# A chunked recurrent scan on one core: how two of five levels of a triangular inverse form their first products

## The chip, the cores and the metric

One NeuronCore of a Trainium2 chip runs the whole program. The metric is device time in microseconds (us), median of three runs. Of the core's engines this case concerns TensorE (PE in the profile, its weight loads PEld), VectorE (DVE), ScalarE (ACT), GpSimd (POOL) and the queue that issues loads (SP).

## The reference, cut to what matters

The program is two layers of a recurrent network and a hybrid layer; the change lies in one stage of the second layer, `rwkv7_scan`. There a state matrix S of 64 x 64 per head is carried over 1024 steps, for 16 heads:

```
def step(S, inp):
    r_t, w_t, k_t, v_t, a_t, b_t = inp
    sa = jnp.einsum('bhvk,bhk->bhv', S, a_t)
    S = S * w_t[:, :, None, :] + sa[..., None] * b_t[:, :, None, :] + v_t[..., None] * k_t[:, :, None, :]
    y = jnp.einsum('bhvk,bhk->bhv', S, r_t)
    return S, y
```

The term `sa` makes a step depend on the one before inside a chunk, too. Taken over a chunk of 64 steps, that is a triangular system: the scores of a against b, below the diagonal, form a matrix N per head, and the chunk needs the inverse of (1 - N).

## The kernel before, in words

The stage `rwkv_scan` (from L2528) works in 16 chunks of 64 steps. The 16 heads lie as 8 tiles m of two halves e: half e of the 128 partitions belongs to head 2m+e. Instructions are written out by hand for each engine, in loops over periods n; the engines meet only through semaphores, and within an engine the order is that of the code.

The inverse X of a chunk grows by doubling. It starts with blocks of 2 and has five **levels** l = 0 to 4 that merge blocks of 2, 4, 8, 16 and 32 into blocks twice as large. One level of one chunk takes a **first product** W = N times X (`grow`, L2717; its right side is the transposed X, the tile XT), a copy of W out of PSUM into `Wt` (`w_out` on ACT, L2832), a **second product** of W and X (`spread`, L2730), an addition into X on DVE (`x_out`, L2984) and a transposition into XT for the next level (L2966). POOL forms N for the level by a mask (`level`, L2933) and starts a chunk's X (`begin`, L2920 and L2923).

A chunk doesn't run through its levels at once. A period n has five steps j = 0 to 4, and `STEPS` says which chunk and which level each serves: level 0 of chunk n, level 2 of chunk n-1, level 4 of chunk n-2, level 1 of chunk n, level 3 of chunk n-1. `inverse(w, x)` issues the first product of this step (w) and then the second product of the step before (x):

```
def inverse(w, x):
    if w is not None:
        grow(w)
    if x is not None:
        spread(x)
```

Between the steps PE has the rest of the scan: `state` and `out_of_scores` (L2772, L2791) between j=0 and j=1, `score` (L2690) between j=1 and j=2, `zed` (L2749, L2752) and, for even n, transpositions `in_time` (L2703) between j=2 and j=3, `out_of_state` (L2783) between j=3 and j=4, `u_step` (L2762) and, for odd or even n, `in_time` after j=4.

All of it is fp32, and each matmul shows as two weight loads and two matmul records in the trace. PE's 128 x 128 array is used in parts, by where the operands and the output lie. `grow` merges the two heads of a tile: contraction over all 128 rows, output on 64 columns, the moving side 2 x 32 columns wide, the rows of the other head being zeros in XT. That is 8 matmuls, and the output of the two heads lies side by side on the same 64 partitions:

```
mw = pe.matmul(part_of_two(paired[iw % 2][half(m % 2), :, m // 2, :], lw), NT[:, iw % NTS, m, :],
               part_of_two(XT[:, cw % TURNS, :, m, :], lw), start=True, stop=True)
```

so `w_out` needs four copies to bring each head's W to its own half. `spread` works on each head alone, 16 matmuls over 64 rows: head e reads from rows of half e and writes to half e, so it uses the two quarters of the array on the diagonal, (rows e, columns e). `state` and `out_of_scores` use 128 rows by 64 columns, `in_time` 64 by 128, `zed` and `out_of_state` the two diagonal quarters, `u_step` (rows e, columns 1-e) the two others, and `score` all four in turn, with 128 moving columns.

Of the kernel before, what the change touches and what calls it, by code (L numbers as in the profile page):

```python
# [9 lines left out]
DT = D // P  # L10
# [65 lines left out]
def build(nc, A, out, stop=None, start=None):  # L76
    fp32, r32 = mybir.dt.float32, mybir.dt.float32r
    ALU, ACT = mybir.AluOpType, mybir.ActivationFunctionType
    ds = bass.ds
    ctx = ExitStack()  # L80
    with ctx:
# [7 lines left out]
        def sig(name):  # L89
            if name not in signals:  # L90
                signals[name] = Signal(name, *semaphores.pop(0))
                made_in[-1].append(name)
            return signals[name]
# [69 lines left out]
        def after(name, n):  # L163

            s = sig(name)
            return s.sem, s.at(n)

        def tick(name, by=1):
            return sig(name).sem, by

        def passed(counts):
            for name, n in counts.items():
                sig(name).passed(n)
# [159 lines left out]
        class Operand:  # L333
# [32 lines left out]
            def sum(self, dve, m):  # L366
                dve.wait_ge(*after("x_sq", DT * self.z + m + 1))
                if m > 1:
                    dve.wait_ge(*after("sum_done", (DT - 1) * self.z + m - 1))
                dve.tensor_tensor(self.rms, self.rms, self.sq[m % len(self.sq)], ALU.add).then_inc(*tick("sum_done"))  # L370
# [2157 lines left out]
        def rwkv_scan(QD, pc, o, room):  # L2528
# [4 lines left out]
            NTS = 5  # L2533
            TURNS = 3
            smask, slevel, sfirst, seye, ops, rt, at = room.mask, room.level, room.first, room.eye, room.ops, room.rt, room.at
            G, BK, UV, XX, XT, Gx, NT, Wt, Z, S, grown = (room.G, room.BK, room.UV, room.XX, room.XT, room.Gx, room.NT, room.Wt, room.Z,
                                                           room.S, room.grown)
            bank = [ps[b // 2][:, b % 2, :] for b in range(8)]
            eight = [b.rearrange("p (m t) -> p m t", m=DT) for b in bank]
# [3 lines left out]
            TURNED = {"B": BT, "K": KT, "V": VT}  # L2543
            STEPS = ((0, 0), (1, 2), (2, 4), (0, 1), (1, 3))
            LAG = {l: back for back, l in STEPS}

            def half(e):
                return slice(e * HEAD, (e + 1) * HEAD)
# [4 lines left out]
            def part(t, l, b):  # L2553

                return t.rearrange("p m (g b c) -> p (m g) b c", b=2, c=2 << l)[:, :, b, :]

            def part_of_tile(t, l, b):
                return t.rearrange("p (g b c) -> p g b c", b=2, c=2 << l)[:, :, b, :]

            def part_of_two(t, l):  # L2560

                return t.rearrange("p e (g b c) -> p e g b c", b=2, c=2 << l)[:, :, :, 0, :]

            def chunk(n):
                return 0 <= n < NC

            def step(n, j):

                c, l = n - STEPS[j][0], STEPS[j][1]
                return (c, l) if chunk(c) else None  # L2570
# [6 lines left out]
            order, turned_order = {}, {}  # L2577
            for n in PERIODS:
                for j in range(5):
                    if step(n, j) is not None:  # L2580
                        order[step(n, j)] = len(order)
                        if STEPS[j][1] < LEVELS - 1:
                            turned_order[step(n, j)] = len(turned_order)

            def turned_in(n, j):

                if n % 2 == 0 and chunk(n):
                    return {2: (n // 2, "B"), 4: (n // 2, "V")}.get(j)
                if n % 2 == 1 and chunk(n + 1):
                    return {4: (n // 2 + 1, "K")}.get(j)  # L2590
# [51 lines left out]
            with nc.Block() as block:  # L2642
# [30 lines left out]
                def _(pe):  # L2673
# [33 lines left out]
                    def grow(w):  # L2707

                        cw, lw = w
                        iw = order[w]  # L2710
                        if lw == 0:
                            pe.wait_ge(*after("sc_turned", 2 * cw + 2))
                        else:
                            pe.wait_ge(*after("sc_XT", 2 * turned_order[cw, lw - 1] + 2))
                        pe.wait_ge(*after("sc_NT", iw + 1))
                        for m in range(DT):
                            mw = pe.matmul(part_of_two(paired[iw % 2][half(m % 2), :, m // 2, :], lw), NT[:, iw % NTS, m, :],  # L2717
                                           part_of_two(XT[:, cw % TURNS, :, m, :], lw), start=True, stop=True)
                        mw.then_inc(*tick("pe_W"))

                    def spread(x):

                        cx, lx = x
                        ix = order[x]
                        pe.wait_ge(*after("sc_W", 4 * ix + 4))
                        if ix >= 2:
                            pe.wait_ge(*after("sc_XX", ix - 1))
                        for m in range(DT):
                            for e in range(2):
                                mx = pe.matmul(part_of_tile(eight[2 + ix % 2][half(e), m, :], lx, 1), Wt[lx][half(e), m, :],  # L2730
                                               part_of_tile(XX[half(e), cx % 4, m, :], lx, 1), start=True, stop=True)
                        mx.then_inc(*tick("pe_XX"))

                    def inverse(w, x):
                        if w is not None:
                            grow(w)
                        if x is not None:
                            spread(x)

                    def zed(n):  # L2740
                        a = n % 2
# [79 lines left out]
                def _(act):  # L2821
                    def w_out(w):
                        if w is None:
                            return
                        c, l = w
                        i = order[w]
                        act.wait_ge(*after("pe_W", i + 1))
                        if c == 0:
                            act.wait_ge(*after("sc_zero", l + 1))
                        for q in range(2):  # L2830
                            for e in range(2):
                                act.activation(part_of_two(Wt[l][half(e), q:DT:2, :], l), part_of_two(paired[i % 2][half(q), e, :, :], l),  # L2832
                                               ACT.Copy).then_inc(*tick("sc_W"))
# [69 lines left out]
                def _(pl):  # L2903
# [4 lines left out]
                    def begin(n):  # L2908
# [6 lines left out]
                        else:  # L2915
                            pl.wait_ge(*after("sc_NT", max(i for (c, l), i in order.items() if c + LAG[l] < n) + 1))
                        for e in range(2):
# [107 lines left out]
            passed({n: 16 * (PAIRS - 1) for n in ("ops_in_ar", "ops_in_bk", "ops_in_v")})  # L3025
            passed({f"ring_{b}": sum(incs[b::RING]) for b in range(RING)})
            passed({n: len(order) for n in ("pe_W", "pe_XX", "sc_NT", "sc_XX")})
            passed({"sc_W": 4 * len(order), "sc_clear": 1})
            passed({n: NC for n in ("sc_eye_added", "pe_Z", "pe_U", "pe_ys", "pe_y", "sc_S")})
            passed({"pe_S": NC - 1})  # L3030

# [705 lines left out]
        def second_layer():  # L3737
            with ExitStack() as c:
                with ExitStack() as c2:
                    o = sb("rw_o", [P, DT, T], fp32, c2)  # L3740
                    rwkv_scan(QD, pc, o, rooms[0])
# [402 lines left out]
```

## Time and profile before

| | |
|---|---|
| median of 3 runs | 3699.8 us (3696.8 to 3702.39) |
| the profiled execution, its own time | 3701.82 us |
| its span in the trace | 3700.0 us |
| mean granted TensorE clock | 0.978 |
| PE / PEld busy, share of the span | 95% / 77% |
| DVE / ACT / POOL busy, share of the span | 69% / 42% / 33% |
| first and last `grow` (L2717), us from the start | 1609.4 to 1910.5 |

The span is what the trace covers; the time of an execution is a little longer. PE busy counts a matmul from its start to its modelled end, so matmuls that overlap in the array hide each other; the starts of the weight loads (PEld) tell more exactly when an instruction went. In a row of the timeline, equal neighbours are merged into one with their count: its duration reaches from the first start to the last end.

### The profile page before, as it was taken

The page shows a single profiled execution, that of the slowest core. Times are in us where ns is not written, and L with a number is a line of the kernel's source. Part 1 is how long each engine was busy: PE and PEld are TensorE (multiplying, and loading weights), DVE is VectorE, ACT ScalarE, POOL GpSimd, SP SyncE. Part 2 cuts the span into 40 slices and gives each one's busy share as a digit, 9 for nine tenths or more (in the row PEclk, how much of TensorE's full clock was granted, in tenths as well). Part 3 has the DMA queues.
Part 4 walks back from the last instruction along what each step waited for, and adds up shares of the span by engine and source line. Part 5 has one row for each costly group of instructions (what it writes and reads, how often), then busy time and mean ns, then how long its engine had stood idle before and what let it go on. Part 6 is the DMA issues. An engine that isn't in the chain of part 4 may idle for free. (4 is left out here: it accounts for less than half of the span.)

```text
span 3700.0 us, 52938 instructions
## 1 busy us (share of the span) xinstructions
PE 3505.0 (95%) x22404; PEld 2857.0 (77%) x22404; DVE 2538.4 (69%) x2268; ACT 1550.6 (42%) x1832; POOL 1205.4 (33%) x560
## 2 busy tenths in 40 slices
PE   8999999999999998979998999999998999998896
PEld 6778788887877776668876788887876888887775
DVE  5563767578866875867766676678867888884422
ACT  5563533334443336856655433334444222224212
POOL 1125444545532211245533444545531000000221
PEclk9999999999999999979999999999999999999998
DMA  2112123344313243853323123354312222223322
GB/s 102 41 51 66 55 97 111 103 174 148 106 60 106 70 138 105 248 173 95 112 71 114 60 91 111 103 185 137 113 54 99 88 83 89 89 74 117 129 68 108
DMA packets 218026, 383.16 MB, mean 104 GB/s; under 512 B 16576, under 2 KB 119104, under 8 KB 213824
## 3 DMA queue, kind: packets, MB, share of 16 engines
q1 hardware_dynamic: 171328, 302.05, 25.2%
q10 hardware_dynamic: 46464, 77.74, 5.9%
q8 instruction: 178, 2.92, 0.3%
q14 instruction: 56, 0.46, 0.0%
HBM read 275.40 MB, written 103.81 MB: 102 GB/s over the span
## 5 line engine op out<-in xcount | busy, mean ns | idle before, releaser
L270 POOL TENSOR_TENSOR wlo2A<-wraw2A,whi2A 128x1024 fp32r<-128x1024 f32 (+1 forms) x5 | 11.0, 2194 | 565.0 <-ACT whi2A L260 565.0
L3642 DVE SCALAR_TENSOR_TENSOR H<-hy_cu,par,H 128x1024 f32<-128x1024 f32 x120 | 153.4, 1278 | 0.1
L270 POOL TENSOR_TENSOR wlo1C<-fast_raw,whi1C 128x1024 fp32r<-128x1024 f32 (+1 forms) x40 | 111.0, 2775 | 113.8 <-ACT whi1C L260 113.8
L270 POOL TENSOR_TENSOR wlo0B<-fast_raw,whi0B 128x1024 fp32r<-128x1024 f32 (+1 forms) x40 | 112.1, 2802 | 106.0 <-ACT whi0B L260 106.0
L270 POOL TENSOR_TENSOR wlo1A<-fast_raw,whi1A 128x1024 fp32r<-128x1024 f32 (+1 forms) x40 | 111.5, 2787 | 105.6 <-ACT whi1A L260 105.6
L270 POOL TENSOR_TENSOR wlo0A<-fast_raw,whi0A 128x1024 fp32r<-128x1024 f32 (+1 forms) x40 | 111.6, 2791 | 103.5 <-ACT whi0A L260 103.5
L270 POOL TENSOR_TENSOR wlo1B<-fast_raw,whi1B 128x1024 fp32r<-128x1024 f32 (+1 forms) x39 | 108.0, 2770 | 113.5 <-ACT whi1B L260 113.5
L3642 DVE SCALAR_TENSOR_TENSOR hy_odd<-hy_cu,par,hy_odd 128x1024 f32<-128x1024 f32 x112 | 143.1, 1278 | 0.1
L1008 DVE TENSOR_TENSOR fast_xl<-fast_xr,fast_xh 128x2048 fp32r<-128x2048 f32 (+1 forms) x42 | 127.7, 3063 | 21.3 <-ACT fast_xh L849 21.3
L270 POOL TENSOR_TENSOR wlo0C<-fast_raw,whi0C 128x1024 fp32r<-128x1024 f32 (+1 forms) x39 | 108.1, 2771 | 104.0 <-ACT whi0C L260 103.9
L943 DVE TENSOR_TENSOR fast_g<-fast_g,flow_rms 128x1024 f32<-128x1024 f32 x44 | 128.9, 2930 | 1.5
L2966 DVE STREAM_TRANSPOSE sc_XT<-sc_XX 64x512 f32<-64x512 f32 x160 | 113.0, 706 | 20.6 <-POOL sc_XX L2923 15.8
L2832 ACT ACTIVATE sc_Wt<-psA 64x128 f32<-64x128 f32 x320 | 87.7, 274 | 60.3 <-PE psA L2717 53.6
L2730 PE MATMUL psB<-sc_XX,sc_Wt 64*64 64x32 f32 x2560 | 96.1, 226 | 9.0 <-ACT sc_Wt L2832 4.5
L835 ACT ACTIVATE fast_g<-fast_g 128x1024 f32<-128x1024 f32 x44 | 46.6, 1060 | 127.4 <-DVE fast_g L943 127.4
L2730 PEld LDWEIGHTS psB<-sc_XX,sc_Wt 64*64 64x64 f32 x2560 | 86.9, 141 | 16.4 <-issue 6.0
L270 POOL TENSOR_TENSOR wlo0C<-wraw0A,whi0C 128x1024 fp32r<-128x1024 f32 (+1 forms) x16 | 39.5, 2469 | 168.3 <-ACT whi0C L260 168.3
L270 POOL TENSOR_TENSOR wlo0A<-wraw0A,whi0A 128x1024 fp32r<-128x1024 f32 (+2 forms) x15 | 33.7, 2245 | 171.0 <-ACT whi0A L260 170.9
L2984 DVE TENSOR_TENSOR sc_XX<-psB,sc_XX 128x256 f32<-128x256 f32 x80 | 33.9, 423 | 72.1 <-PE psB L2730 71.8
L2456 DVE SCALAR_TENSOR_TENSOR flow_rms<-flow_rms,hawk_room_b 128x1024 f32<-128x1024 f32 x10 | 12.3, 1226 | 98.1 <-ACT flow_rms L2294 98.1
L849 ACT ACTIVATE fast_xh<-fast_xr 128x2048 fp32r<-128x2048 f32 (+1 forms) x42 | 74.0, 1763 | 11.2 <-DMA fast_xr<-ffn_x 11.2
L2920 POOL TENSOR_TENSOR sc_XX<-sc_G,sc_first 64x512 f32<-64x512 f32 x32 | 40.6, 1267 | 117.0 <-DVE sc_G L2960 115.7
(1553 smaller groups left out, 11594.5 us busy)
## 6 DMA issues: line engine op xcount, KB each, us to landing
fast_raw<-ffn_in_dram SPq DMA_DIRECT2D x88, 512.0 KB, 3.9
fast_xr<-ffn_x SPq DMA_DIRECT2D x28, 1024.0 KB, 6.0
fast_raw<-ffn_out_dram SPq DMA_DIRECT2D x32, 512.0 KB, 3.7
sc_ops<-rw_arbkv SPq DMA_DIRECT2D x14, 1024.0 KB, 5.8
wraw1A<-hybrid_in_dram SPq DMA_DIRECT2D x24, 512.0 KB, 3.5
wraw1B<-hybrid_in_dram SPq DMA_DIRECT2D x24, 512.0 KB, 3.5
ffn_x<-fast_g ACTq DMA_DIRECT2D x22, 512.0 KB, 3.2
ffn_x<-fast_e ACTq DMA_DIRECT2D x22, 512.0 KB, 2.8
```

What stands on the lines that cost most here:

```text
L270: eng.tensor_tensor(self.slot(wlo, n), self.raw[n], self.slot(whi, n).bitcast(fp32), ALU.subtract)\
L835: act.activation(g[:, :, z, :], g[:, :, z, :], ACT.Silu).then_inc(*tick("q_silu"))
L849: act.activation(part(hx, v, i), part(lr, v, i), ACT.Copy).then_inc(*tick("x7_hi"))
L943: dve.tensor_tensor(g[:, :, h, :], g[:, :, h, :], wide(h), ALU.mult).then_inc(*tick("q_g"))
L1008: dve.tensor_tensor(part(lx, v, i), part(lr, v, i), part(hx, v, i).bitcast(fp32), ALU.subtract)\
L2456: dve.scalar_tensor_tensor(out=e, in0=e, scalar=1.0, in1=tz, op0=ALU.add, op1=ALU.mult)\
L2730: mx = pe.matmul(part_of_tile(eight[2 + ix % 2][half(e), m, :], lx, 1), Wt[lx][half(e), m, :], part_of_tile(XX[half(e), cx % 4, m, :], lx, ...
L2832: act.activation(part_of_two(Wt[l][half(e), q:DT:2, :], l), part_of_two(paired[i % 2][half(q), e, :, :], l), ACT.Copy).then_inc(*tick("sc_W"))
L2920: pl.tensor_tensor(XX[half(e), n % 4, :, :], G[half(1 - e), n % 4, e, :, 0:CHUNK], by_m(sfirst[:, :])[half(1 - e), :, :], ALU.mult).then_i ...
L2966: dve.transpose(XT[half(1 - e), n % TURNS, e, :, :].rearrange("p m t -> p (m t)"), XX[half(e), n % 4, :, :].rearrange("p m t -> p (m t)")) ...
L2984: dve.tensor_tensor(mine, part(eight[2 + k % 2], l, 1), mine, ALU.add).then_inc(*tick("sc_XX"))
L3642: op = dve.scalar_tensor_tensor(out=acc, in0=c[:, j:j + T], scalar=w, in1=acc, op0=ALU.mult, op1=ALU.add)
```

## The change

`NARROW = (1, 2)` names two levels whose first products are no longer merged. For these, `grow` only waits, and the product is issued as 16 matmuls over 64 rows, head e on (rows 1-e, columns e). They are issued inside `spread`, the second product of the step before (which belongs to another chunk): for each m two of the narrow first products, then two second products. Where there is no second product in that step, `alone` issues them by themselves. The output of head e lies on half e at once, so `w_out` takes one copy of 128 partitions in place of four of 64. Levels 0, 3 and 4 stay merged. The semaphore count of the copies (`pieces`, `copied`) follows.

```
+            NARROW = (1, 2)
...
+            pieces = [1 if l in NARROW else 4 for c, l in order]
+
+            def copied(i):
+                return sum(pieces[:i + 1])
...
                         pe.wait_ge(*after("sc_NT", iw + 1))
+                        if lw in NARROW:
+                            return
                         for m in range(DT):
                             mw = pe.matmul(part_of_two(paired[iw % 2][half(m % 2), :, m // 2, :], lw), NT[:, iw % NTS, m, :],
                                            part_of_two(XT[:, cw % TURNS, :, m, :], lw), start=True, stop=True)
                         mw.then_inc(*tick("pe_W"))
 
-                    def spread(x):
+                    def spread(x, w=None):
 
                         cx, lx = x
                         ix = order[x]
-                        pe.wait_ge(*after("sc_W", 4 * ix + 4))
+                        pe.wait_ge(*after("sc_W", copied(ix)))
                         if ix >= 2:
                             pe.wait_ge(*after("sc_XX", ix - 1))
+                        narrow = w is not None and w[1] in NARROW
+                        if narrow:
+                            cw, lw = w
+                            iw = order[w]
                         for m in range(DT):
+                            if narrow:
+                                for e in range(2):
+                                    mw = pe.matmul(part_of_tile(eight[iw % 2][half(e), m, :], lw, 0), NT[half(1 - e), iw % NTS, m, :],
+                                                   part_of_tile(XT[half(1 - e), cw % TURNS, e, m, :], lw, 0), start=True, stop=True)
+                                if m == DT - 1:
+                                    mw.then_inc(*tick("pe_W"))
                             for e in range(2):
                                 mx = pe.matmul(part_of_tile(eight[2 + ix % 2][half(e), m, :], lx, 1), Wt[lx][half(e), m, :],
                                                part_of_tile(XX[half(e), cx % 4, m, :], lx, 1), start=True, stop=True)
                         mx.then_inc(*tick("pe_XX"))
...
                         if x is not None:
-                            spread(x)
+                            spread(x, w)
+                        elif w is not None and w[1] in NARROW:
+                            alone(w)
...
+                        if l in NARROW:
+                            act.activation(part(Wt[l][:, :, :], l, 0), part(eight[i % 2], l, 0), ACT.Copy).then_inc(*tick("sc_W"))
+                            return
                         for q in range(2):
                             for e in range(2):
```

The first place is PE's queue at step j=1 of a period, between `out_of_scores` and `score`. `sc_Wt_332` and `sc_Wt_334` are the copies of W for levels 0 and 2; a row gives line, output, inputs, form and count. Before:

```order
L2772 MATMUL psD<-sc_UV,sc_BK 64x64 x16
L2791 MATMUL psC<-sc_G,sc_UV 64x64 x16
L2717 MATMUL psA<-sc_XT,sc_NT 64x2x4x8 x8
L2730 MATMUL psB<-sc_XX,sc_Wt_332 64x16x2 x16
L2690 MATMUL psC<-sc_ops 64x128 x16
```

The same place now; its third and fourth row follow each other eight times, of which one is shown:

```order
L2801 MATMUL psD<-sc_UV,sc_BK 64x64 x16
L2820 MATMUL psC<-sc_G,sc_UV 64x64 x16
L2743 MATMUL psA<-sc_XT,sc_NT 64x4x8 x2
L2748 MATMUL psB<-sc_XX,sc_Wt_332 64x16x2 x2
L2696 MATMUL psC<-sc_ops 64x128 x16
```

Eight first products over 128 rows ahead of sixteen second ones have become sixteen over 64 rows, two by two between the second ones.

The second place is ACT's queue over a period, from the copy of level 2 (j=1) to the copy of level 3 (j=4); `sc_Wt_333` is level 1. Before:

```order
L2832 ACTIVATE sc_Wt_334<-psA 64x4x4x8 x4
L2832 ACTIVATE sc_Wt_336<-psA 64x4x32 x4
L2856 ACTIVATE sc_Z<-psC 128x512
L2832 ACTIVATE sc_Wt_333<-psA 64x4x8x4 x4
L2842 ACTIVATE sc_Gy<-sc_G 64x512 x2
```

And now:

```order
L2860 ACTIVATE sc_Wt_334<-psA 128x32x8
L2864 ACTIVATE sc_Wt_336<-psA 64x4x32 x4
L2888 ACTIVATE sc_Z<-psC 128x512
L2860 ACTIVATE sc_Wt_333<-psA 128x64x4
L2874 ACTIVATE sc_Gy<-sc_G 64x512 x2
```

The copies of levels 1 and 2 have shrunk from four to one each; the order of the rest is the same.

## Rows read from the trace of the kernel before

**Rows 1.** The page's first part: busy us, share of the span, instructions.
```profile
PE 3505.0 (95%) x22404; PEld 2857.0 (77%) x22404; DVE 2538.4 (69%) x2268; ACT 1550.6 (42%) x1832; POOL 1205.4 (33%) x560
```
**Rows 2.** Windows, steady part of the scan: stretch, us, busy (count) by engine, clock.
```profile
1659.73:1896.34 236.61, 220.20 (x6660) 206.33 (x6656) 173.28 (x280) 152.78 (x396) 126.27 (x101) 0.99 0.32 92
```
**Rows 3.** Waits of PEld, same stretch: total us, times, longest.
```profile
PEld psB L2730 <- issue: 6.0, 6, 1.9
...
PEld psB L2730 <- ACT sc_Wt L2832: 1.1, 1, 1.1
```
**Rows 4.** Timeline of PEld, step j=3, odd n: start us, duration us, instruction, count.
```profile
1780.16 0.20 PEld L2752 LDWEIGHTS psD<-sc_S,sc_at 64*64 64x64 f32 x4
1780.43 0.55 PEld L2717 LDWEIGHTS psA<-sc_XT,sc_NT 128*64 128x64 f32 x16
1781.04 1.01 PEld L2730 LDWEIGHTS psB<-sc_XX,sc_Wt 64*64 64x64 f32 x32
1781.97 1.02 PEld L2783 LDWEIGHTS psC<-sc_rt,sc_S 64*64 64x64 f32 x32
```
**Rows 5.** Timeline of PEld, step j=3, even n, after transpositions.
```profile
1797.10 0.14 PEld L2703 LDWEIGHTS psD<-sc_eye,sc_ops 64*128 64x128 f32 x1
1797.31 0.55 PEld L2717 LDWEIGHTS psA<-sc_XT,sc_NT 128*64 128x64 f32 x16
```
**Rows 6.** Timeline of PEld, step j=1 and the score behind it.
```profile
1788.72 1.02 PEld L2791 LDWEIGHTS psC<-sc_G,sc_UV 128*64 128x64 f32 x32
1789.66 0.55 PEld L2717 LDWEIGHTS psA<-sc_XT,sc_NT 128*64 128x64 f32 x16
1790.28 0.95 PEld L2730 LDWEIGHTS psB<-sc_XX,sc_Wt 64*64 64x64 f32 x30
...
1791.93 1.00 PEld L2690 LDWEIGHTS psD<-sc_ops 64*64 64x64 f32 x32
```
**Rows 7.** Timeline of PEld where a second product (L2730) meets u_step (L2762).
```profile
1784.40 0.14 PEld L2762 LDWEIGHTS psD<-sc_Z,sc_XX 64*64 64x64 f32 x2
1784.42 0.14 PEld L2730 LDWEIGHTS psB<-sc_XX,sc_Wt 64*64 64x64 f32 x2
1784.46 0.14 PEld L2762 LDWEIGHTS psD<-sc_Z,sc_XX 64*64 64x64 f32 x2
1784.48 0.14 PEld L2730 LDWEIGHTS psB<-sc_XX,sc_Wt 64*64 64x64 f32 x2
```
**Rows 8.** Timeline of PEld behind the scan: fp32 matmuls with 512 moving columns.
```profile
1921.09 0.19 PEld L3083 LDWEIGHTS psD<-rw_o,const 128*128 128x128 f32 x1 [0.24 <-issue]
1921.52 0.19 PEld L3083 LDWEIGHTS psD<-rw_o,const 128*128 128x128 f32 x1 [0.24 <-issue]
```
**Rows 9.** Groups by line and form, the scan: count, busy us, mean ns.
```profile
L2832 ACT ACTIVATE sc_Wt<-psA 64x128 f32<-64x128 f32 x320 | 87.7, 274 | 60.3 <-PE psA L2717 53.6
...
L2856 ACT ACTIVATE sc_Z<-psC 128x512 f32<-128x512 f32 x10 | 6.0, 598 | 18.8 <-PE psC L2752 18.8
```
**Rows 10.** Timeline of ACT, the copies of W around rows 6.
```profile
1787.47 1.22 ACT L2832 ACTIVATE sc_Wt<-psA 64x128 f32<-64x128 f32 x4
```
**Rows 11.** Timeline of DVE and of PEld, where VectorE's chain is closest to PE.
```profile
1749.55 0.42 DVE L2984 TENSOR_TENSOR sc_XX<-psB,sc_XX 128x256 f32<-128x256 f32 x1
...
1751.38 0.65 DVE L2991 COPY sc_UV<-psC 64x512 f32<-64x512 f32 x1
...
1752.17 1.01 PEld L2772 LDWEIGHTS psC<-sc_UV,sc_BK 128*64 128x64 f32 x32
```
**Rows 12.** Timeline of ACT and PEld, start of the scan.
```profile
1624.88 1.21 ACT L2832 ACTIVATE sc_Wt<-psA 64x128 f32<-64x128 f32 x4 [1.48 <-PE psA L2717]
...
1625.65 0.94 PEld L2717 LDWEIGHTS psA<-sc_XT,sc_NT 128*64 128x64 f32 x16 [1.00 <-DVE sc_XT L2966]
1626.71 1.47 PEld L2730 LDWEIGHTS psB<-sc_XX,sc_Wt 64*64 64x64 f32 x26
```
**Rows 13.** Timeline, last periods: a second product that waits for ACT.
```profile
1886.21 1.01 PEld L2730 LDWEIGHTS psB<-sc_XX,sc_Wt 64*64 64x64 f32 x32 [1.12 <-ACT sc_Wt L2832]
```

More of the change, by code:

```diff
@@ L2732, in spread, with alone @@
                         mx.then_inc(*tick("pe_XX"))
+                    def alone(w):
+                        cw, lw = w
+                        iw = order[w]
+                        for m in range(DT):
+                            for e in range(2):
+                                mw = pe.matmul(part_of_tile(eight[iw % 2][half(e), m, :], lw, 0), NT[half(1 - e), iw % NTS, m, :],
+                                               part_of_tile(XT[half(1 - e), cw % TURNS, e, m, :], lw, 0), start=True, stop=True)
+                        mw.then_inc(*tick("pe_W"))
                     def inverse(w, x):
@@ L3027, in rwkv_scan @@
             passed({n: len(order) for n in ("pe_W", "pe_XX", "sc_NT", "sc_XX")})
-            passed({"sc_W": 4 * len(order), "sc_clear": 1})
+            passed({"sc_W": sum(pieces), "sc_clear": 1})
             passed({n: NC for n in ("sc_eye_added", "pe_Z", "pe_U", "pe_ys", "pe_y", "sc_S")})
```

## The prediction, made before the changed kernel ran

> **What bounds the kernel now.** I read the page's first part, then the scan by windows, then PE's waits, then the timeline of PE's weight loads. PE is busy 95% of the span [rows 1]. Over the steady part of the scan, 1659.7 to 1896.3 us, it is busy 220 of 236.6 us at a granted clock of 0.99, against 173 for DVE, 153 for ACT and 126 for POOL [rows 2]. In its waits there almost nothing comes from another engine: one wait for ACT of 1.1 us; the larger ones are "issue", in which PE waits for nothing that the profile shows [rows 3]. So the stage is bound by how fast PE takes its matmuls, and the timeline must say what one costs.
>
> A second product: its 32 loads start at 1781.04, `out_of_state` follows at 1781.97, so 0.93 us or 29 ns a load. A first product takes 16 loads and 0.61 us until the next group (1780.43 to 1781.04) [rows 4]; at 29 ns it would be 0.46, and 0.15 goes where PE passes from 128 x 64 to 64 x 64. On the way in it is the same: four loads from 1780.16 put the next one at 1780.28, and it comes at 1780.43 [rows 4], 0.15 later; behind transpositions the first product is late by as much (1797.10 to 1797.31, where they stand 0.06 apart) [rows 5]. Behind `out_of_scores`, of the same shape, there is no such gap: 1788.72 plus 0.93 is 1789.65, and it comes at 1789.66 [rows 6].
>
> **Is 29 ns a floor of PE, or of a quarter of the array?** The sum hangs on this. A second product uses two quarters, the diagonal ones; `u_step` uses the two others. Where they meet, both advance at once: pairs of loads of `u_step` start at 1784.40 and .46, those of the second product between them at 1784.42 and .48 [rows 7]. Each stream keeps its own step of 0.06 us for two loads, the one that a second product has alone, so four go in the time of two, some 14.5 ns a load. The score says the same at length. Behind the scan an fp32 matmul record with 512 columns takes 0.43 us [rows 8], 0.84 ns a column, so one with 128 holds its place 0.107 us; yet 32 loads of the score go in 1.00 us, first start to last end [rows 6]; less 0.13 for the last one itself that is 28 ns from start to start. Four are under way at once, on four quarters, issued as the change issues its own: two off the diagonal, then two on it.
>
> The Trainium skill has a rule against this: "TensorE: Matmul & The Clock Gate", section "Wait — 56ns, not 53.3ns?", states that starts of matmuls never come closer than about 25 ns. By it the 64 loads of a mixed step would take 1.6 us or more and the change would lose; the row where both streams run shows 14.5 ns, though over eight loads only, and I follow the row.
>
> **The change, part by part.**
>
> *A narrow step.* It now issues 32 first and 32 second loads on four quarters. Bounds: 0.93 us, if the quarters run side by side, and 64 x 0.029 = 1.86, if a load costs 29 ns wherever it goes. I take 0.93, as the meeting [rows 7] has the same shapes and the same quarters. Step j=1, behind `out_of_scores`: before 0.62 (1789.66 to 1790.28) + 0.93 = 1.55 [rows 6]; after, a switch of 0.15 going in and 0.93, so 1.08: minus 0.47. Step j=3, odd n, behind `zed`: before 0.15 + 0.61 + 0.93 = 1.69; after 0.93, as no switch is left: minus 0.76. Even n, behind transpositions: one switch stays, minus 0.61. In full periods j=1 comes 12 times (n = 3 to 14), j=3 seven times odd and seven times even (n = 2 to 15): 5.6 + 5.3 + 4.3 = 15.2 us less on PE.
>
> *What may be late next.* A chain outside PE runs nearly as long as a period: score, DVE's masking, POOL's start of the next chunk, DVE's transposition, the addition behind j=4, its transposition, the copy of U, `state`. Step j=1 lies in this chain and shortens it too; step j=3 does not, so its gain can't exceed the slack between the chain and PE. I looked for that slack in each period from 1659 to 1896, as DVE's idle time ahead of the addition plus the time from the copy's end to `state`. In the closest one the addition at 1749.55 follows without idle time, the copy ends at 1752.03 and `state` starts at 1752.17: 0.14 [rows 11]. In one other it is 0.7, elsewhere over 1. Lost: about 0.7 us in all. What is late next, then, is U from DVE, in periods without an issue wait.
>
> *The copies.* Four of 64x128 at 274 ns become one of 128x256; between 274 and 598 ns for 512 columns [rows 9] that is about 0.38 us, so some 0.7 us less per narrow step on an engine that waits for PE. I count nothing: PE's work covers it. W comes no later: the last narrow load is due 0.9 us after the step's start instead of 0.41, the copy is shorter by more.
>
> *The new wait.* The narrow products now stand behind the wait for the copy of the step before. In the steady part this is past: the copy of j=0 ends at 1788.69 [rows 10], and the narrow step begins no earlier than 1789.8. Nothing. The later semaphore `pe_W` is also waited for by POOL, five steps on, whose busy time is half the stretch [rows 2]; nothing. DVE waits for it at level 4 alone, which stays as it was. SP's loads hang on semaphores of other groups.
>
> *More instructions.* 256 more matmuls are 512 more loads. PEld is idle 30.3 us over 6656 loads [rows 2], 4.5 ns each, switches among them: plus 0 to 2.3, I take 1.2.
>
> *Ends of the stage.* At the start a first product goes at 1625.65 and the second of the other chunk at 1626.71; ACT has finished the copies that the latter needs at 1624.88 + 1.21 = 1626.09 [rows 12], and then both can begin together: 0.6 less, and I count as much for the next period: minus 1.2. Near the end a second product waits 1.12 us for ACT [rows 13], behind four copies of level 2 that become one: minus 0.8. Where a narrow product is alone (three times) I count nothing.
>
> Sum: -15.2 + 0.7 + 1.2 - 1.2 - 0.8 = **-15.3 us**. The profiled execution took 3701.8 us, hence 3686.5; the median of the runs is 2 us lower than that execution, so I predict **3684.5 us** against 3699.8, 0.41% less.
>
> **Rivals.**
>
> *Loads go at 29 ns all the same (slower).* A mixed step takes 1.86 us if PE can't keep four quarters fed over 64 loads in a row; in the trace it does so for eight narrow loads, and at length only with wide ones. Then j=1 costs 0.15 + 1.86 - 1.55 = +0.46, j=3 +0.17 (odd) and +0.32 (even): 5.5 + 1.2 + 2.2 = 8.9; the start loses 1 rather than gains; with 1.2 for the instructions +11 us, 3711. It decides from about 22 ns a load (1.4 us a step), where j=1 breaks even. Against it stand rows 7 and the score. Chance 0.12.
>
> *The chain over DVE and POOL binds every period (a smaller gain).* If j=3 gives nothing and only j=1, the ends and the instructions count: -5.6 - 2.0 + 1.2 = -6.4, 3693.4. For it: without issue waits the slack is near 0.14 [rows 11], and a period made shorter by PE is closer to the chain throughout. Against it: all but two periods showed 1 us or more. Chance 0.13.
>
> *The copy comes too late for the narrow step*, so that the change trades one wait for another: the 1.1 us above speak against it; a late copy of 0.5 us in each of 28 steps would eat 14 us and leave no change. Chance 0.05.
>
> **How the numbers follow.** Forecast 0.70, the others as given. A measurement of this kernel can tell some 0.2%, 7.4 us, from no change. The forecast's own spread is 4 us (the step at 0.93 to 1.05, the slack, the instructions, the clock at the start, runs that spread over 5.6 us), 3677 to 3692, so nearly all of it is faster by more than that; of the second rival 0.4. Faster 0.70 x 0.96 + 0.05 = 0.72; slower 0.11, the first rival less a little; the rest, 0.17, no change. The range, 3677 to 3698, holds the forecast and the second rival.
>
> **What would show it.** Right: in the profile after, the mixed step's narrow and second loads start about 14.5 ns apart, and the step runs some 1 us from its first load to the next group; the steady part is about 14 us shorter; ACT's copies of levels 1 and 2 are 32 of about 0.4 us; where PE now waits for another engine, it is for U from DVE at `state`. Wrong: a mixed step of 1.5 us or more, or PE waiting before the narrow loads for ACT in most periods.

## The result, and the profile after

The changed kernel takes **3714.2 us** (five runs, 3705.3 to 3719.5) against 3699.8: ratio 1.0039, 95% interval 1.0022 to 1.0056. It is slower by 0.4%, on the other side of what was forecast and outside the range. The profiled execution has a span of 3712.4 us; behind the scan the two kernels take the same (1780.7 us before, 1779.7 after).

The page's first part, and the window from the first to the 14th `state`, to be held against [rows 1, 2]:

```profile
PE 3510.2 (95%) x22916; PEld 2860.3 (77%) x22916; DVE 2536.3 (68%) x2268; ACT 1529.5 (41%) x1736; POOL 1206.4 (32%) x560
```
```profile
1663.00:1909.90 246.90, 222.12 (x7076) 205.85 (x7072) 171.94 (x280) 135.18 (x319) 126.16 (x102) 0.94 0.31 89
```

The steady part takes 246.9 us instead of 236.6, with 416 more weight loads; its granted clock is 0.94 where it was 0.99, and PE's busy share fell from 93% to 90%. Yet the mixed step does what was forecast. Timeline of PEld, step j=1 of an even period (start, duration, instruction; the rows left out repeat the pairs every 0.058 us):

```profile
1797.46 0.14 PEld L2743 LDWEIGHTS psA<-sc_XT,sc_NT 64*64 64x64 f32 x2
1797.47 0.14 PEld L2748 LDWEIGHTS psB<-sc_XX,sc_Wt 64*64 64x64 f32 x2
1797.51 0.14 PEld L2743 LDWEIGHTS psA<-sc_XT,sc_NT 64*64 64x64 f32 x2
...
1798.34 0.14 PEld L2748 LDWEIGHTS psB<-sc_XX,sc_Wt 64*64 64x64 f32 x2
1798.76 0.89 PEld L2696 LDWEIGHTS psC<-sc_ops 64*64 64x64 f32 x32 [0.28 <-issue]
```

Its 64 loads start within 0.89 us, some 14 ns apart: four quarters run side by side at length. ACT's copies of levels 1 and 2 are 32 of 384 ns, where 0.38 us was expected (groups by line and form):

```profile
L2860 ACT ACTIVATE sc_Wt<-psA 128x256 f32<-128x256 f32 x32 | 12.3, 384 | 30.8 <-PE psA L2743 19.1 <-PE psA L2757 11.1
```

The time comes back as waits of PE for nothing that the profile shows. Waits of PEld in the steady part (total us, times, longest), to be held against [rows 3]:

```profile
PEld psB L2748 <- issue: 14.5, 13, 3.0
PEld psA L2725 <- issue: 3.1, 12, 1.1
PEld psC L2696 <- issue: 2.4, 7, 0.5
PEld psA L2743 <- issue: 2.2, 3, 1.0
```

The mixed steps (L2748 and L2743) hold most of it, where the largest row was 6.0 us before; the score's row (L2696) is in part a wait of another kind, below.

**Where in the instruction stream they lie.** I numbered all of PE's records by their start. In the kernel before, the 18 long gaps between loads that count as stalls below stand at the same number modulo 256, give or take two; in the changed kernel 26 do. One DMA queue, named `instruction`, moves packets of 16 KB. DMA of 1660 to 1896 us, changed kernel (queue and kind: packets, MB, share of 16 engines):

```profile
q8 instruction: 54, 0.88, 1.6%
```

54 packets in a stretch in which PE passes some 54 blocks of 256 instructions: PE's code comes from memory in blocks of 256, and it stops where the next has not come. The trace's records of these packets bear it out. All 26 stalls of the changed kernel end 2.3 to 3.2 us behind the start of such a packet, all 18 of the kernel before 2.4 to 2.8. The packet takes 1.1 us (median) with loads or without; what the loads move is its start. In the changed kernel it starts 1.2 us (median) behind PE's entry into the block ahead where the loads keep the DMA engines less than 10% busy in between (36 blocks), and 2.5 to 3.7 us behind it ahead of the five longest stalls, where they keep them three quarters busy or more.

The windows from one such place to the next (length in us, busy and count of PE, PEld, DVE, ACT, POOL, clock, share of the DMA engines, GB/s) show what a block takes; waits are instructions too, but not counted here, and what reaches over an edge counts twice, so 256 show as some 250 to 270:

```profile
1793.50:1797.59 4.09, 4.08 (x125) 3.84 (x127) 2.25 (x5) 3.18 (x8) 2.56 (x3) 1.00 0.03 8
1797.59:1801.17 3.58, 3.36 (x134) 2.97 (x135) 3.46 (x6) 1.31 (x3) 0.00 (x0) 1.00 0.03 7
1801.17:1806.38 5.21, 4.33 (x125) 4.01 (x124) 3.81 (x7) 1.69 (x5) 2.90 (x3) 1.00 0.63 201
1806.38:1812.67 6.30, 3.34 (x126) 3.15 (x127) 1.84 (x3) 4.96 (x11) 4.33 (x4) 1.00 0.56 173
1812.67:1818.54 5.87, 5.86 (x125) 5.50 (x126) 3.05 (x6) 3.03 (x8) 2.73 (x3) 0.65 0.32 90
```

In the block from 1806.38 PE is busy 3.34 of 6.30 us. In the kernel before, the blocks of the steady part with a DMA share below 0.1 take 4.10 us in the mean (22 blocks), those at 0.5 or more 5.00 (13); after, 3.92 (22) and 4.85 (13). What moves there are the scan's own loads (`ops`, `at`, `rt`, 512 to 1024 KB each).

**The clock.** The last row above is at 0.65: the granted clock falls to its lower level, 1.2 GHz, behind a long stall. The longest half-speed stretch, cut at the stall and at the clock's edges:

```profile
1843.00:1846.60 3.60, 3.56 (x124) 3.42 (x125) 2.90 (x5) 0.87 (x2) 2.28 (x2) 1.00 0.88 288
1846.60:1849.02 2.42, 0.22 (x14) 0.11 (x8) 0.00 (x0) 0.00 (x0) 1.51 (x2) 0.89 0.50 93
1849.02:1854.94 5.92, 5.92 (x126) 5.68 (x127) 1.84 (x3) 4.57 (x10) 3.02 (x3) 0.50 0.42 143
1854.94:1858.80 3.86, 3.86 (x70) 3.51 (x66) 2.41 (x4) 1.42 (x5) 3.17 (x3) 0.51 0.03 7
1858.80:1860.80 2.00, 2.00 (x70) 1.96 (x70) 1.08 (x2) 1.90 (x5) 0.00 (x0) 1.00 0.85 237
```

PE stands for 2.4 us amid a mixed step while loads move, and then runs 9.8 us at half speed. The steady part has five such falls, 30.7 us in all, each behind a stall of 1.8 to 3.2 us; before, it had one, 6.8 us, behind a stall of 1.6. Not every long stall brings one: in the kernel before two of 2.3 and 2.1 us did not.

**A wait that I had overlooked.** In the timeline above the score (L2696) starts 0.4 us behind the last load of the mixed step, at no end of a block. ACT at that time:

```profile
1796.70 0.59 ACT L2881 ACTIVATE sc_BK<-psC 64x512 f32<-64x512 f32 x1 [0.37 <-PE psD L2801]
1797.32 0.59 ACT L2881 ACTIVATE sc_BK<-psD 64x512 f32<-64x512 f32 x1
1797.94 0.60 ACT L2897 ACTIVATE rw_o<-psC 128x512 f32<-128x512 f32 x1
```

The score's first bank (psC) is the one that holds y, and `y_out` (L2897) copies it only from 1797.94 to 1798.54, behind two copies of the transposed K. With a step of 1.55 us ahead of the score this was past; with one of 1.08 it is not.

**The account of the steady part.** Every gap from one weight load to the next falls into one class: up to 0.12 us (the array's own pace), 0.12 to 0.4 (switches of shape and short waits), over 0.4 at a block's end (stalls), over 0.4 elsewhere (waits for other engines and banks). In us, before and after, of one execution each: pace 177.8 at full and 5.4 at half clock, after 156.5 and 24.7; short gaps 31.4 and 30.4; stalls 19.2 (18 of them) and 28.6 (26); other waits 2.9 and 6.8, of which eight at the score take 3.6, where there was none before. With the half-clock pace counted at half, the array saves 180.5 - 168.9 = 11.6, the lower clock costs 9.7, stalls 9.4, other waits 3.9, and short gaps give 1.0: +10.4 in all, and 10.3 is what the stretch grew.

### The profile page after: what moved, and what is told of

Same layout as the page of the kernel before. It is cut to its first block and busy times, and to the rows that moved or that the text cites. A ratio compares the mean times of both kernels' runs of the same rounds, so it can differ in the third digit from the quotient of the medians.

```text
span 3712.4 us, 53866 instructions
## 1 busy us (share of the span) xinstructions
PE 3510.2 (95%) x22916; PEld 2860.3 (77%) x22916; DVE 2536.3 (68%) x2268; ACT 1529.5 (41%) x1736; POOL 1206.4 (32%) x560
## 5 line engine op out<-in xcount | busy, mean ns | idle before, releaser
L2748 PE MATMUL psB<-sc_XX,sc_Wt 64*64 64x32 f32 x2560 | 100.1, 229 | 13.9 <-issue 11.4
L2748 PEld LDWEIGHTS psB<-sc_XX,sc_Wt 64*64 64x64 f32 x2560 | 90.3, 145 | 20.7 <-issue 14.5
L2864 ACT ACTIVATE sc_Wt<-psA 64x128 f32<-64x128 f32 x192 | 52.9, 275 | 54.7 <-PE psA L2725 50.6
```

## Experiments

Three theories were tried. **S**: TensorE is bound by the supply of its instructions, and 64 more per chunk cost what the quarters save; later, **S1**: the scan's loads lengthen the supply, **S2**: they don't. **W**: the gain goes to the bank wait and the chain over DVE and POOL. **C**: the packed steps themselves let the clock fall. Each was timed beside the kernel before on the same chip, whose median was 3697.4 to 3703.3 us; compare ratios. The account of the steady part of each profile, in the classes above (us):

| kernel | median, ratio to before (95%) | steady | pace full + half clock | stalls | other |
|---|---|---|---|---|---|
| before | 3699.8 | 236.6 | 177.8 + 5.4 | 19.2 (18) | 2.9 |
| changed | 3714.2, 1.0039 (1.0022 to 1.0056) | 246.9 | 156.5 + 24.7 | 28.6 (26) | 6.8 |
| 1 no narrow products | 3687.6, 0.9958 (0.9945 to 0.9971) | 223.3 | 165.5 + 8.2 | 11.0 (9) | 10.0 |
| 2 before, 64 more | 3716.1, 1.0037 (1.0024 to 1.0049) | 242.3 | 176.5 + 8.9 | 20.8 (16) | 2.6 |
| 3 before, 64 fewer | 3721.8, 1.0055 (1.0041 to 1.0069) | 246.8 | 199.1 + 5.1 | 5.2 (5) | 0.4 |
| 4 changed, 64 fewer | 3715.8, 1.0040 (1.0025 to 1.0054) | 251.0 | 182.5 + 14.3 | 14.2 (12) | 5.4 |
| 5 before, few loads | 3682.7, 0.9954 (0.9941 to 0.9967) | 220.4 | 181.0 + 0 | 1.7 (3) | 7.8 |
| 6 changed, few loads | 3689.2, 0.9969 (0.9958 to 0.9980) | 225.2 | 170.2 + 0 | 14.4 (20) | 10.2 |
| 7 changed, spaced loads | 3698.9, 0.9996 (0.9986 to 1.0005) | 233.1 | 170.4 + 0 | 27.8 (33) | 5.5 |
| 8 before, spaced loads | 3692.5, 0.9977 (0.9968 to 0.9986) | 228.9 | 180.9 + 0 | 10.1 (15) | 5.6 |
| 9 as 7, y copied earlier | 3694.9, 0.9995 (0.9985 to 1.0005) | 229.9 | 170.7 + 0 | 25.7 (30) | 4.7 |
| 10 spaced, level 1 narrow | 3691.4, 0.9982 (0.9972 to 0.9992) | 225.5 | 176.1 + 0 | 15.4 (17) | 5.1 |
| 11 spaced, level 2 narrow | 3690.3, 0.9979 (0.9970 to 0.9988) | 227.7 | 175.0 + 0 | 12.7 (16) | 6.4 |
| 12 changed, not mixed | 3709.3, 1.0014 (1.0004 to 1.0024) | 243.3 | 179.8 + 14.3 | 18.2 (19) | 0.9 |

**1. The narrow products left out.**

```diff
 for m in range(DT):
-    if narrow:
-        for e in range(2):
-            mw = pe.matmul(part_of_tile(eight[iw % 2][half(e), m, :], lw, 0), ...
-        if m == DT - 1:
-            mw.then_inc(*tick("pe_W"))
     for e in range(2):
         mx = pe.matmul(...)
+        if narrow and m == DT - 1 and e == 0:
+            mx.then_inc(*tick("pe_W"))
```

> The changed kernel with the narrow first products left out wherever a second product runs beside them (their results are missing, so levels 1 and 2 use stale numbers); every wait and every other instruction stays. TensorE gets 128 instructions fewer per chunk (32 weight loads and 32 matmuls per narrow step). Theory S (supply: TensorE's instructions come in blocks of 256, some 4.1 us apart in the stalls of both traces, and 64 more per chunk cost more than the array time that the quarters save): 128 x 16 ns x 14 chunks = up to 29 us less than the changed kernel, 3685 to 3700 us, with half of its stalls gone. Theory W (the gain is lost to a wait for a PSUM bank at the score and to the chain over VectorE and GpSimd): the mixed step takes 0.93 us with or without its narrow half, so 3710 to 3716. Theory C (the granted clock falls because of the packed steps): a step with less in it gives the clock no more reason to stay up, 3712 or more.

Measured 3687.6, 0.42% under before: the products that lie on quarters idle anyhow cost about 30 us. That is S; W, by which the step would have taken as long, falls. C's forecast fails too, but the packing itself went with the products, so it is number 6 that tests C.

**2. The kernel before with 64 instructions more per chunk.**

```diff
+                        idle = w is not None and w[1] in (1, 2)
                         for m in range(DT):
+                            if idle:
+                                e = m % 2
+                                pe.matmul(part_of_tile(eight[ix % 2][half(e), m, :], lx, 0), Wt[lx][half(1 - e), m, :],
+                                          part_of_tile(XX[half(1 - e), cx % 4, m, :], lx, 1), start=True, stop=True)
                             for e in range(2):
```

> The kernel before, with eight products added to the second product of the two narrow steps, on the two quarters that stand idle there, into a free bank that nobody reads: 64 instructions more per chunk on TensorE, as many as the change adds, and nothing else (no copy, no wait, no shorter step). Theory S (supply): 10 to 16 us more than before, 3709 to 3716 us, with stalls at the same places of the instruction stream. Theories W (bank wait and chain) and C (clock falls because of the packed steps): nothing of the sort is touched and the array has more to do, 3697 to 3703.

Measured 3716.1, +0.37%: nearly as many instructions as the change adds (464 weight loads and as many matmuls; the change has 512, since its narrow products also run in steps without a second product), with none of its other effects, cost as much as the whole change. In the profiled execution the steady part grew by only 5.7 us of this, spread over short gaps, stalls and the clock, and the stage by 9.5 (321.9 to 331.4); 3.9 lie ahead of the stage, in code that is the same.

**3 and 4. 64 instructions fewer, by second products over the whole array.** W of both heads of a tile goes into one block-diagonal operand (in a corner of `o` that is written last), so that 8 matmuls replace 16, in levels 0 and 1 of the kernel before, and in levels 1 and 2 of the changed one.

```diff
+                        if both(x):
+                            for m in range(DT):
+                                mx = pe.matmul(part_of_tile(eight[2 + ix % 2][:, m, :], lx, 1), Wb[lx][:, m, :],
+                                               part_of_tile(XX[:, cx % 4, m, :], lx, 1), start=True, stop=True)
+                            mx.then_inc(*tick("pe_XX"))
+                            return
```

> The kernel before, with the second products of levels 0 and 1 as eight products with a block-diagonal stationary operand of 128 x 128 instead of sixteen of 64 x 64: 64 instructions fewer per chunk on TensorE (level 1 of the last chunk stays as it was). Theory S (supply): 8 to 14 us less than before, 3686 to 3692 us, if the wider loads take about 58 ns (two of 64 columns); the step itself then keeps its 0.93 us. Theory W and theory C: 16 loads of 58 ns are 0.93 us as before, a switch of 0.15 us in two steps of a chunk may go (up to 4 us), 3695 to 3702.

> The changed kernel, with the second products of levels 1 and 2 (those that run alone) as eight products with a block-diagonal stationary operand of 128 x 128: as many TensorE instructions per chunk as the kernel before, and the mixed steps kept (level 2 of the last two chunks stays as it was; the copies of levels 1 and 2 become two each). Theory S (supply): the array time that the mixed steps save comes out, 15 to 29 us less than the changed kernel, 3685 to 3699. Theory W (bank wait and chain): the array time of these steps stays 0.93 us and the waits stay, 3709 to 3716. Theory C (clock): the mixed steps are all there, 3710 or more.

Both missed. One cause lies in the loads. Timeline of PEld in number 3, the wide second product with what stands ahead and behind:

```profile
1787.75 0.55 PEld L2725 LDWEIGHTS psA<-sc_XT,sc_NT 128*64 128x64 f32 x16
1788.38 1.86 PEld L2738 LDWEIGHTS psB<-sc_XX,rw_o 128*128 128x128 f32 x16
1790.28 0.86 PEld L2698 LDWEIGHTS psD<-sc_ops 64*64 64x64 f32 x32
```

16 loads of 128 x 128 start 111 ns apart (1.86 us less 0.19 for the last one, over 15), where I had put 58. That adds nearly 1 us to every such step. Number 4 lies in the ranges of W and C, but these too were worked out with 58 ns, so it speaks for neither. The stalls did what S says, though: from 19.2 us to 5.2, and from 28.6 to 14.2. The kernels test the supply, not the gain.

**5 and 6. The scan's loads cut to one eighth**, in the kernel before and in the changed one.

```diff
-sp.dma_start(ops[:, :, first:first + count, :], QD[p, :, :, first:first + count, :]).then_inc(...)
+sp.dma_start(ops[:, 0:1, first:first + count, :], QD[p, :, 0:1, first:first + count, :]).then_inc(...)
```

> The kernel before, with the scan's own loads (ops of the next pair, at, rt) cut to one eighth: only row block 0 of 8 is loaded, so the numbers of the other blocks are those of the first pair; every instruction on every engine, every wait and the number of transfers stay. Theory S1 (a block of 256 instructions takes 4.0 us when no data moves and up to 6 us when these loads run, so the long stalls of TensorE are the loads' doing): the stalls of 1 us and more go, 8 to 14 us less than before, 3686 to 3692 us. Theory S2 (the pace of the blocks is the same whatever the data does): 3697 to 3704 us.

> The changed kernel, with the scan's own loads (ops, at, rt) cut to one eighth as in the run beside it (the numbers of row blocks 1 to 7 are those of the first pair). Theory S1 (the loads make the stalls long, the stalls make the clock fall): stalls of 1 us and more and the half-clock stretches go, 14 to 20 us less than the changed kernel, 3694 to 3700 us; it stays behind the kernel before with as few loads, since 56 blocks of 4.0 us are 226 us of the steady part and 53 are 214. Theory S2 (the pace is the same whatever the data does): 3711 to 3717. Theory C (the packed steps make the clock fall by themselves): the half-clock stretches stay, over 20 us of them, and with them 10 us.

Measured 3682.7 and 3689.2: 17 us (0.46%) less than before, and some 26 us less than the changed kernel (1.0039 to 0.9969); both came out below the range that S1 gave them (3686 to 3692 and 3694 to 3700). S2 falls. C falls too: all mixed steps are there, no stall is over 1.2 us, and the steady part is at full clock from end to end. The windows of the two steady parts:

```profile
1656.32:1876.71 220.39, 213.70 (x6661) 201.86 (x6657) 173.16 (x281) 152.68 (x397) 126.66 (x102) 1.00 0.06 16
```
```profile
1657.66:1882.83 225.17, 209.78 (x7077) 193.84 (x7073) 171.91 (x281) 134.88 (x319) 126.42 (x102) 1.00 0.06 16
```

Here the bare mechanism stands. Without loads in the way the kernel before has almost no stall (1.7 us): its array is the bound. In the changed one the array is 10.8 us quicker, and 14.4 us of stalls stand in its place; its 59 whole blocks from 1659 to 1895 take 4.00 us in the mean (2.9 to 5.2), and no other steady part on record has less per block (4.08 to 4.94). At that pace an instruction on TensorE costs 4.00 / 256 = 15.6 ns. The timed runs agree for quarters that stand idle: number 1 left out 1856 instructions for about 30 us, number 2 added 928 for 14.5, 16 ns each.

**7 and 8. The same loads in smaller transfers, started step by step.** The five transfers of a pair become fourteen of 256 KB, each behind another step of PE:

```diff
-load(p + 1, AT, 2, "ops_in_ar", after("pe_score", 4 * p + 4))
-load(p + 1, BT, 2, "ops_in_bk", after("pe_time", 3 * p + 2))
-load(p + 1, VT, 1, "ops_in_v", after("pe_time", 3 * p + 3))
+n = 2 * p
+load(p + 1, AT, 2, "ops_in_ar", [done("pe_score", 2 * n + 4), second(n, 2), done("pe_Z", n - 1), done("pe_time", 3 * p + 2)])
+load(p + 1, BT, 2, "ops_in_bk", [second(n, 3), done("pe_ys", n - 1), second(n, 4), done("pe_U", n - 1)])
+load(p + 1, VT, 1, "ops_in_v", [done("pe_time", 3 * p + 3), second(n + 1, 1)])
```

> The changed kernel, with the same loads in 14 smaller transfers per pair instead of 5 (two to four row blocks each), each started at another step of TensorE's order, so that no more than 256 KB move at once; everything is computed. Theory S1: the delay of one block is at most that of a small transfer, below 1 us, so the long stalls and the clock's falls shrink: 5 to 15 us less than the changed kernel, 3699 to 3709. Theory S2: no difference, 3711 to 3717; a late load would add a wait at the score.

> The kernel before, with its loads spaced in the same way; everything is computed. Theory S1: 4 to 10 us less than before, 3690 to 3696. Theory S2: no difference, 3697 to 3704.

Measured 3698.9 and 3692.5, both as S1 has it, the first at the edge of its range. The kernel before with spaced loads is 0.23% faster than before, and so beats both. Its steady part, then that of the changed kernel with spaced loads:

```profile
1662.75:1891.67 228.92, 218.08 (x6660) 204.22 (x6656) 173.18 (x281) 152.63 (x397) 126.57 (x102) 1.00 0.34 96
```
```profile
1661.60:1894.69 233.09, 210.39 (x7076) 194.26 (x7072) 172.36 (x281) 134.81 (x319) 126.48 (x102) 1.00 0.34 94
```

As many bytes move, at a share of 0.34, but the clock stays at 1.00. The changed kernel now has more stalls (33), the longest of 1.5 us.

**9. Number 7 with y copied out earlier.**

```diff
-                        if turned_in(n - 1, 4):
-                            for e in range(2 if even else 1):
-                                for a in ((1,) if even else (0, 1)):
-                                    time_out(*turned_in(n - 1, 4), e, a)
-                        if chunk(n - 3):
-                            y_out(n - 3)
...
+                        for e in range(2):
+                            if turned_in(n - 1, 4):
+                                for a in ((1,) if even else (0, 1)):
+                                    time_out(*turned_in(n - 1, 4), e, a)
+                            if e == 0 and chunk(n - 3):
+                                y_out(n - 3)
```

> The changed kernel with spaced loads, and with ScalarE's copy of y moved ahead of the second half of the transposed K in even periods (as it is in odd ones), so that the bank that the score waits for comes free some 0.6 us sooner. Theory W: the waits of 0.41 to 0.47 us ahead of the score go, 2 to 4 us less than the run with spaced loads alone (3698.9), 3694 to 3697. Theory S (supply): these waits go too, but TensorE then meets the next block 0.4 us earlier and waits there instead: 3697 to 3700.

The ratio is that of number 7 (0.9995 and 0.9996), which agrees with S; the median itself, 3694.9, lies in W's range, on a chip whose kernel before was 4 us quicker. With intervals of 0.1% on both sides the 2 to 4 us of W are not excluded, so the time leaves it undecided. The account shows the waits at the score going from four to two: those ahead of its first bank are gone, as they should be if y was behind them, and the two of 0.47 us ahead of its second bank stay.

**10 and 11. One narrow level alone**, with spaced loads: `NARROW = (1,)` and `NARROW = (2,)`.

> Spaced loads, and only level 1 (step j=3) in the narrow form, level 2 as before: 32 more instructions per chunk than the kernel before, 32 fewer than the changed one; array time 0.61 to 0.76 us less per chunk. Theory S: 54.7 blocks of 4.0 us are 219 us, close under the array's time, so part of the saved time comes out: 3686 to 3694, about the same as the kernel before with spaced loads (3692.5). Theory W: nothing of the wait at the score (that is j=1's), the gain of this step is whole: 3682 to 3685.

> Spaced loads, and only level 2 (step j=1) in the narrow form: the same 32 more instructions per chunk, array time 0.47 us less, about the price of 32 instructions at 4.0 us per 256 (0.50 us), and the bank wait at the score. Theory S and theory W both: no gain, 3691 to 3698; below 3690 both are wrong.

Ratios 0.9982 and 0.9979, against 0.9977 with no narrow level: neither gains. For number 10 that is S, and W, by which the gain of level 1 is whole, falls; for number 11 both forecast the same, so it decides nothing between them. The median of number 11 is 0.7 us under its expected range, on a chip whose kernel before was 4 us quicker.

**12. The changed kernel, narrow products ahead of the second products and not between them.**

```diff
+                        if w is not None and w[1] in NARROW:
+                            alone(w)
                         for m in range(DT):
-                            if narrow:
-                                for e in range(2):
-                                    mw = pe.matmul(...)
```

> The changed kernel with all its instructions, but the narrow first products of a step issued ahead of the second products and not between them: the two pairs of quarters no longer work side by side, so a step takes 2 x 0.93 us of array time instead of 0.93, 27 such steps of the full periods, 25 us more. Theory S (TensorE waits for its instructions, and array time only shows where none is missing): what is added to the array comes off the stalls, so only 3 to 14 us more than the changed kernel, 3717 to 3728, with less than half of the 28.6 us that its stalls take in the steady part. If array time counts in full: 3736 to 3742.

A miss, and an instructive one: 3709.3 and 1.0014, by its ratio not slower than the changed kernel (1.0039) and rather faster, although PE's pace adds up to 187.0 us instead of 168.9. How much faster stays open: the median of the kernel before differed by 6 us between two sets of runs on this chip, and in the profiled executions the two stages take the same (330.3 and 330.6 us). In the steady part the 18 us more of array time are outweighed by 10.4 less of stalls, 5.2 less from the clock, 5.9 less of other waits and 0.4 less of short gaps. So with these loads, side by side the quarters gained nothing that the time shows: the sooner PE is through a block, the longer it stood at its end, and the clock fell behind the longer stalls.

## Why the prediction was wrong

- **The step that failed: "More instructions".** 512 more loads at the idle time of a load, plus 1.2 us. By number 2 the price is 14.5 us (9 to 18 by its interval), of which 9.5 stand in the stage of its profiled execution; at 15.6 ns, 512 loads with their matmuls are 16. I had read the issue waits of [rows 3] as a small disturbance, and not asked where in the instruction stream they lie, though they were the largest waits there.
- **"So the stage is bound by how fast PE takes its matmuls"** was true only in part: numbers 5 and 8 show 8 to 16 us of the steady part that were the supply's, in the kernel before already. So array time that was saved came back as stalls: in number 6, 10.8 us saved and 14.4 us of stalls in their place.
- **The clock** had no term in the sum. Its falls behind the longer stalls cost 9.7 us of the steady part.
- **Is 29 ns a floor?** Right. The 64 loads of the mixed step start some 14 ns apart, so the rival of 29 ns is refuted over 64 loads. With it goes, for products on four quarters, the rule of about 25 ns in the Trainium skill ("TensorE: Matmul & The Clock Gate", section "Wait — 56ns, not 53.3ns?"). The array saved 11.6 us in the steady part (10.8 in number 6), of some 14 forecast for it.
- **The chain over DVE and POOL, U from DVE.** That rival did not come to bear: one wait for U of 0.5 us in the steady part. What I did overlook is the banks that the score needs, y's among them: the waits there take 3.6 us.
- **The copies** are as forecast, and hidden but for one wait of 0.7 us.
- **The slower rival had the sign, not the cause.** Its 3711 is 3 us from what was measured, but by loads at 29 ns, so that is luck.
- **Ends of the stage.** Not separated from the rest: the stage as a whole is 8.7 us longer (321.9 to 330.6 from its first matmul to the next stage's), the steady part 10.3, so the ends gave about 1.6 of the 2 forecast. The other 4.7 us of the profiled executions lie ahead of the stage, in code that is the same; I give them no cause. Over the fourteen traces the stage begins between 1594.4 and 1602.1 us, with that code the same in all.

"Runtime: NRT & Kernel Launch" of the Trainium skill, section "Instruction fetch mechanics", says that engines fetch their code in blocks of 256 instructions while they run, at a cost that is mostly hidden. The place of the stalls agrees with the blocks; hidden they are not, with 28.6 of 246.9 us.

The packets also say how a block comes to some 4 us though its packet moves in 1.1: with few loads (number 6) it starts 1.3 us behind PE's entry into the block ahead, and where PE stalls it goes on 2.5 us behind that start (medians), 3.8 together. What stays open: why the packet starts no sooner, what fills the time between its landing and PE's start, and where the loads hold it up.

## What to carry to other kernels

Where matmuls are small, count TensorE's instructions and not only its array time: here 256 of them took 4.00 us in the mean with hardly a load in the way, so an instruction cost 15.6 ns even on an idle quarter, and packing that added instructions did not pay. If issue waits stand in the profile, see whether they recur every 256 instructions and whether loads move there; loads in smaller pieces, spaced over the work, were worth 0.23% in the kernel before, with TensorE's matmuls as they were. And a step made shorter needs a look at every bank behind it, not only at the data.

## What the runs showed of the hardware that was not expected

- TensorE stalls at the ends of blocks of 256 instructions: 4.00 us a block in the mean with few loads; in the kernel before 5.00 where the DMA share is 0.5 or more and 4.10 below 0.1. Each stall of both kernels ends 2.3 to 3.2 us behind the start of a 16 KB packet of the instruction queue, which starts later when loads move.
- Five times the granted clock of the changed kernel's steady part fell to 1.2 GHz, behind stalls of 1.8 to 3.2 us; with spaced or few loads, the same mixed steps and stalls of 1.5 us at the longest, it stayed at 2.4 GHz.
- fp32 loads of 128 x 128 start 111 ns apart, of 128 x 64 on the two column halves in turn 27 ns in the mean (16 in 0.55, less 0.14 for the last), of 64 x 64 on two quarters 29 ns, on four some 14 ns.
